# Smaller block products in the chunk scan, with earlier releases and moved side work in the expert loop of a hybrid decoder step

## Chip, cores and metric

One NeuronCore of a Trainium2 chip runs the whole kernel in one launch. The metric is device time in microseconds (us) of one execution; the kernel before takes 1165.14 us, the median of 3 runs (1164.94 to 1165.79).

## What is computed

One decoder layer for 336 tokens: 16 learned meta tokens and 256 prompt tokens, and 8 sample sequences of 8 tokens. A combined projection feeds an RWKV-7 time mixing (group A, 8 heads of 64) and a convolution module (group B); then comes a mixture of 32 experts, 4 per token, and a last norm. All arrays are float32.

```python
def step(s, inp):                      # wkv7_scan, per head, token after token
    r_t, w_t, k_t, v_t, kk_t, b_t = inp
    sa = jnp.einsum('bhvk,bhk->bhv', s, kk_t)
    s = s * w_t[:, :, None, :] - sa[..., None] * b_t[:, :, None, :] + v_t[..., None] * k_t[:, :, None, :]
    y = jnp.einsum('bhvk,bhk->bhv', s, r_t)
...
gt = jnp.minimum(xe @ w_gate[e] + b_gate[e], SWIGLU_LIMIT)
up = jnp.clip(xe @ w_up[e] + b_up[e], -SWIGLU_LIMIT, SWIGLU_LIMIT)
return ((up + 1.0) * gt * jax.nn.sigmoid(SWIGLU_ALPHA * gt)) @ w_down[e] + b_down[e]
```

The kernel runs the scan in chunks of 64 tokens: within a chunk the recurrence becomes a triangular system, so each of 48 head chunks (6 chunks of 8 heads) needs the inverse of a unit lower triangular 64x64 matrix.

## The kernel before

All engines run their own program, and semaphores order them. The program has three stages. The first (to about 131 us) does the projections and the convolution, and is not changed beyond one small mask. The second stage starts with the **scan** (`scan_sp`, `scan_pool`, `scan_act`, `scan_pe`, `scan_dve`) and goes on in the same block with the output projection, the router and the **expert loop**.

**The block inverses.** The masked scores lie in `SC`. VectorE inverts the 16x16 diagonal blocks; the results are turned into `Acol` and `ATcol`. ScalarE spreads `ATcol` into the transposed block diagonal `ATall`, VectorE spreads `Acol` into `A` (`spread_a`). Two levels then join blocks, 16 to 32 and 32 to 64, for four of the six chunks, in two halves p = 0 and 1 of 16 head chunks each. At each level TensorE multiplies the score matrix `Nm` by the transposed inverse (`level_g`), VectorE masks the product into `E` (`level`, 64x64), and TensorE multiplies by `A` (`level_a`); at the lower level it also makes the new transposed inverse. ScalarE copies each product out of PSUM. All are 64x64 by 64x64 products, written by `square` (L1271) and `square_crossed` (L1281); float32 products stand twice in the trace, so 16 products are 32 records. The five chunks of the prompt then run in order: L1312 and L1320 are the helpers `each` and `four_ways` of that part.

**GpSimd and SyncE.** GpSimd makes `Nm` from the scores, and later splits the gate and up biases into three bfloat16 parts (L1844 to L1848, after `e_ready` has reached 4, the last mask of the levels). SyncE issues nearly all DMAs in one order: twelve copies of the split biases (L1049, they wait for the split), `b_down`, sixteen stores of the sample states (L1058, four after each `sout_ready`), the kept rows, the router's weights, and then the expert weights.

**The weight stream.** Each of 32 experts has six *units* of 2 MB (two halves of gate, up and down), numbered k = 0, 1, 2 and on. Unit k goes into the slot k mod 8. `start_unit` (L1714) issues it when TensorE has counted `unit_used` up for unit k - 8. Slots 6 and 7 of the first round are free only when the output projection has read its weights. Units 8 and 9 are loaded in quarters, as TensorE uses the first two units (`first_quarter`).

**One expert on TensorE** (`body`): gate (units 6e and 6e + 1), up (two units), the sums of the expert before (`combine`, L2249), the gathered rows of the next expert (`next_rows`, L2133), the turned activations (`turn_act`), the turned selection (`turn_p`), the turned rows of the next expert (`turn(xg, 5)`, L2140), then down (two units). Units are multiplied in `product` (L2166). The first expert also turns the gates (L2307); the second expert's `combine` starts with six products that add `b_down` (L2244, `biased`). On VectorE `make_table`, a chain of some 35 small operations (L2478 to L2508) that lists blocks beyond an expert's 64 rows, stands between the first and the second expert; its result is read after the last expert. ScalarE's `take_rows` copies the gathered rows and `take_act` the turned activations.

Of the kernel before, what the change touches and what calls it, by code (L numbers as in the profile page):

```python
# [14 lines left out]
ALU = mybir.AluOpType  # L15
ACT = mybir.ActivationFunctionType
# [45 lines left out]
def build(nc, a):  # L62
    ctx = ExitStack()
    with ctx:
# [88 lines left out]
        sel2 = take(2, 32)  # L153
        cursor[0] = mixer_start + 16832
# [191 lines left out]
        with nc.Block() as block:  # L346
# [373 lines left out]
            def _(dve):  # L720
# [48 lines left out]
                V.tensor_scalar(same16, geq[:, 4, :], -1.0, 1.0, ALU.mult, ALU.add)  # L769
# [190 lines left out]
        def side_tile(v):  # L960
# [10 lines left out]
        E = [pair_tile(at_word(o, 512)) for o in (4736, 23424)]  # L971
        A = [pair_tile(at_word(20864 + 512 * p, 512)) for p in range(NP3)]
        AT = [pair_tile(at_word(22400 + 512 * p, 512)) for p in range(2)]
# [7 lines left out]
        ATall = at_word(22400, 16, 4, 16)  # L981
# [10 lines left out]
                 "g_done", "e_ready", "a_done", "at_done", "a_ready", "at_ready",  # L992
                 "kx_ready", "sz_done", "sz_read", "own_done", "w5_done", "wc5_ready", "u5_done", "un5_ready",
# [34 lines left out]
        G_BANK, AT_BANK = (7, 6), (4, 5)  # L1028
        A_BANK = {4: (2, 3), 5: (4, 2)}
# [32 lines left out]
        def scan_pool(pool):  # L1062
            T = nc.gpsimd
            T.memset(inv, 0.0).then_inc(S["inv_set"], 1)
# [3 lines left out]
            pool.wait_ge(S["bon_ready"], 1)  # L1068
            for p in range(2):
                pool.wait_ge(S["sc_read"], 2 * p + 2)  # L1070
                for q in range(2):
                    for i in range(2):
                        T.tensor_tensor(Nm[p][side(i), q], SC[side(i), 2 * p + q, :, i, 1, :],
                                        b2(identc[side(i)], NPAIR), ALU.subtract).then_inc(S["n_ready"], 1)
                        pool.wait_ge(S["n_ready"], 4 * p + 2 * q + i + 1)

        def scan_act(act):
# [45 lines left out]
            for p in range(2):  # L1123
                for b in range(4):
                    last = nc.scalar.activation(ATall[:, 8 * p:8 * p + 8, b, :], ATcol[:, 8 * p:8 * p + 8, :], ACT.Identity,
                                                scale=same16[:, 16 * b:16 * b + 1])
                last.then_inc(S["at0_ready"], 1)
# [3 lines left out]
            def level(l, p):  # L1131
                if l == 4:
                    act.wait_ge(S["at_done"], p + 1)
                    nc.scalar.copy(AT[p], bank2(AT_BANK[p])).then_inc(S["at_ready"], 1)
                act.wait_ge(S["a_done"], step(l, p))
# [1537 lines left out]
```

## Time and profile before

| | |
|---|---|
| median of 3 runs | 1165.14 us (1164.94 to 1165.79) |
| the profiled execution | 1165.45 us |
| its span | 1163.6 us, granted clock 0.999 |
| TensorE busy | 1122.2 us (96%) |
| VectorE busy | 529.1 us (45%) |
| ScalarE, GpSimd busy | 212.3 us (18%), 34.1 us (3%) |
| DMA | 430.00 MB, mean 370 GB/s |

The span is the time from the first to the last instruction that the profiler saw; 1.85 us lie around it. TensorE's rows are pipelined, so its busy share is not the share of its peak: a product that waits for nothing and one that fills the gap to the next both count as busy. What counts for the end is which wait ends last in each stage.

### The profile page before, as it was taken

How to read it: one execution, taken by the hardware profiler on the slowest of the kernel's cores; microseconds unless marked ns; L12 is line 12 of the kernel's file. 1: busy time of each engine (PE TensorE's matmuls, PEld its weight loads, DVE VectorE, ACT ScalarE, POOL GpSimd, SP SyncE). 2: the span in 40 equal slices, each digit the busy share in tenths (PEclk: the TensorE clock that was granted, in tenths of full speed). 3: DMA queues.
4: the chain of work that ended last, by engine and by line, in shares of the span. 5: the costliest groups of instructions: out<-in, count | busy, mean ns of one | idle time of the engine just before them, and what ended most of it. 6: DMA issues, size and time to landing. Idle time of an engine off the chain costs nothing.

```text
span 1163.6 us, 16613 instructions
## 1 busy us (share of the span) xinstructions
PE 1122.2 (96%) x6608; PEld 480.4 (41%) x6608; DVE 529.1 (45%) x1123; ACT 212.3 (18%) x433; POOL 34.1 (3%) x47
## 2 busy tenths in 40 slices
PE   9999999999999999999999999999999999999997
PEld 7666786643333333333333333333333333333332
DVE  6999965337333333333333333333333333333333
ACT  3265642221111111111111111111111111110012
POOL 0002412000000000000000000000000000000000
PEclk9999999999999999999999999999999999999999
DMA  9724006999999999999999999999999999999995
GB/s 247 214 86 179 20 16 175 429 392 415 417 427 427 429 428 430 427 429 427 430 429 427 430 427 430 428 429 427 430 427 429 430 426 430 429 429 427 429 421 204
DMA packets 58587, 430.00 MB, mean 370 GB/s; under 512 B 16670, under 2 KB 29390, under 8 KB 34220
## 3 DMA queue, kind: packets, MB, share of 16 engines
q1 hardware_dynamic: 58288, 428.84, 89.7%
q10 hardware_dynamic: 260, 0.61, 0.2%
q8 instruction: 27, 0.44, 0.2%
q14 instruction: 12, 0.10, 0.0%
HBM read 424.92 MB, written 4.48 MB: 369 GB/s over the span
## 4 chain that ended last, share of the span: by engine, by line
PE 53%; DMA 29%; DVE 4%; issue 1%; ACT 1%; DVEq 0%; ACTq 0%
PE bank L2166 35%; DMA ring<-in_w_up_dram 26%; PE bank L2133 5%; DMA arena<-in_w_up_dram 3%; PE bank L2140 2%; PE bank L2086 2%; PE bank L1734 2%; DVE arena L2536 1%; DVE arena L2560 1%; PE bank L1312 1%; PE bank L1271 1%; PE bank L2174 1%; PE bank L2192 1%; PE bank L1320 0%; PE bank L278 0%
## 5 line engine op out<-in xcount | busy, mean ns | idle before, releaser
L2166 PE MATMUL bank<-arena 128*64 128x512 f32 x1540 | 344.2, 594 | 11.4 <-DMA arena<-in_w_up_dram 11.2
L2166 PE MATMUL bank<-ring,arena 128*64 128x512 f32 x1532 | 342.2, 594 | 11.8 <-DMA ring<-in_w_up_dram 11.0
L2166 PEld LDWEIGHTS bank<-arena 128*64 128x64 f32 x1540 | 108.0, 136 | 225.8 <-issue 197.9
L2166 PEld LDWEIGHTS bank<-ring,arena 128*64 128x64 f32 x1532 | 108.0, 137 | 225.2 <-issue 198.0
L2560 DVE TENSOR_TENSOR arena<-arena,bank 128x512 f32<-128x512 f32 x180 | 110.0, 680 | 0.0
L2549 DVE SCALAR_TENSOR_TENSOR arena<-bank,arena 128x512 f32<-128x512 f32 x31 | 23.3, 751 | 182.0 <-ACT arena L1928 182.0
L2536 DVE TENSOR_SCALAR arena<-bank 128x512 f32<-128x512 f32 x31 | 21.4, 692 | 179.9 <-PE bank L2174 179.9
L610 PE MATMUL bank<-arena,ring 128*128 128x336 f32 x352 | 102.5, 447 | 0.3 <-DVE arena L751 0.3
L2133 PE MATMUL bank<-arena 128*64 128x512 f32 x372 | 86.7, 599 | 4.3 <-DVE arena L2560 0.6
L1904 ACT COPY arena<-bank 128x512 f32<-128x512 f32 x31 | 18.2, 587 | 354.3 <-PE bank L2133 354.3
L610 PEld LDWEIGHTS bank<-arena,ring 128*128 128x128 f32 x352 | 65.8, 189 | 34.2 <-issue 2.9
L2532 DVE TENSOR_SCALAR arena<-bank 128x512 f32<-128x512 f32 x31 | 21.4, 692 | 113.3 <-PE bank L2174 113.3
L2249 PE MATMUL bank<-arena 64*128 64x512 bf16 x540 | 63.7, 377 | 0.0
L1928 ACT ACTIVATE arena<-bank,arena 128x512 bf16<-128x512 f32 x31 | 21.3, 687 | 225.2 <-PE bank L2166 225.2
L812 DVE SCALAR_TENSOR_TENSOR arena<-ring,arena 128x336 f32<-128x336 f32 x120 | 61.4, 564 | 1.2
L1918 ACT ACTIVATE arena<-arena 128x512 f32<-128x512 f32 x32 | 20.2, 630 | 188.1 <-DVE arena L2532 182.5
L2140 PEld LDWEIGHTS bank<-arena 128*128 128x128 f32 x256 | 36.0, 210 | 27.4 <-DVE arena L2560 24.3
L2140 PE MATMUL bank<-arena 128*128 128x128 f32 x256 | 46.2, 302 | 1.1 <-DVE arena L2443 0.6
L2133 PEld LDWEIGHTS bank<-arena 128*64 128x64 f32 x372 | 24.8, 135 | 53.7 <-issue 52.0
L2249 PEld LDWEIGHTS bank<-arena 64*128 64x128 bf16 x540 | 25.6, 101 | 42.9 <-issue 19.0
L2534 DVE TENSOR_TENSOR arena<-arena 128x512 f32<-128x512 f32 x31 | 21.5, 693 | 21.6 <-ACT arena L1918 21.6
L2552 DVE TENSOR_TENSOR arena<-arena 128x512 bf16<-128x512 f32 x31 | 21.5, 693 | 21.2 <-ACT arena L1930 21.2
(387 smaller groups left out, 785.5 us busy)
## 6 DMA issues: line engine op xcount, KB each, us to landing
ring<-in_w_gate_dram SPq DMA_DIRECT2D x32, 2048.0 KB, 29.8
arena<-in_w_up_dram SPq DMA_DIRECT2D x32, 2048.0 KB, 32.8
arena<-in_w_gate_dram SPq DMA_DIRECT2D x32, 2048.0 KB, 29.9
arena<-in_w_down_dram SPq DMA_DIRECT2D x31, 2048.0 KB, 35.4
ring<-in_w_down_dram SPq DMA_DIRECT2D x31, 2048.0 KB, 35.4
ring<-in_w_up_dram SPq DMA_DIRECT2D x29, 2048.0 KB, 32.9
ring<-in_w_in_dram SPq DMA_DIRECT2D x11, 1024.0 KB, 8.4
ring<-in_w_up_dram SPq DMA_DIRECT2D x11, 512.0 KB, 7.3
```

The costliest lines, as they stand in the source:

```text
L610: mm = M.matmul(bank[:, n % 4, 0:NT], w[:, c, b * P:b * P + P], hT[:, c, :], start=(c == 0), stop=(c == KC - 1))
L812: V.scalar_tensor_tensor(dst, src, w, dst, ALU.mult, ALU.add).then_inc(R["conv_step"], 1)
L1734: mm = nc.tensor.matmul(bank[:, (d + 1) % 2, 0:NT], out_rows(cc)[:, P * d:P * d + P], zT[:, cc - 4, :], start=(cc == 4), stop=(cc == 7))
L2086: mm = M.matmul(bank[:, (d + 1) % 4, 0:NT], out_rows(cc)[:, P * d:P * d + P], yT[:, cc, :], start=(cc == 0), stop=(cc == 3))
L2133: mm = M.matmul(bank[64 * hb:64 * hb + 64, 5, :], sel[0:m, i, :], rows[0:m, i, 512 * hb:512 * hb + 512], start=(i == 0), stop=(i == 2))
L2140: mm = M.transpose(bank[:, b, m * P:m * P + P], src.rearrange("t (p q) -> t q p", q=4)[:, m, :], ident)
L2166: mm = M.matmul(bank[64 * hb:64 * hb + 64, b, :], tokens(cc), rows[:, 512 * hb:512 * hb + 512], start=(cc == 0), stop=(w3 == 2 and cc == K ...
L2249: mm = M.matmul(bank[0:m, CMB_BANKS[2 * i + hb], :], PT[64 * hb:64 * hb + 64, t0:t0 + m], y[64 * hb:64 * hb + 64, :], start=(y is y1 and n ...
L2534: V.tensor_tensor(sg, t1, sg, ALU.mult)
L2536: V.tensor_scalar(u1, bank[:, 1, :], LIMIT, -LIMIT, ALU.min, ALU.max).then_inc(F["mstep"], 1)
L2549: V.scalar_tensor_tensor(yr, bank[:, 2, :], gcol, y1, ALU.mult, ALU.subtract)\
L2560: V.tensor_tensor(o, o, bank[0:m, CMB_BANKS[k], :], ALU.add).then_inc(F["cmb_read"], 1)
```

## The change

- **Smaller products in the levels.** The 32-wide diagonal blocks of `Nm` alone are written, over zeros (eight operations on 32 rows instead of 64), so the lower level's first product takes a 32-column `AT0` and gives 32 columns; ScalarE makes `AT0` in four operations instead of eight. The transposed inverse is made for the upper half alone (32x32). The upper level is now two 32x32 products (`level5_x`, `level5_y`), and its result, the lower left quarter of `A`, is copied by ScalarE and VectorE together (`first_rows`, `second_rows`). The product with `A[2]` (`u5_done`) moves between the two.
- **GpSimd's split** of the biases waits for `at0_ready` 2 instead of `e_ready` 4.
- **Early releases.** Unit 12 is loaded in two halves, the first when half of unit 4 has been used. In the first expert the turned rows of the next one go between the two units of down, and the gates are turned after down; ScalarE copies the activations before the rows.
- **The table** is made after the second expert, not after the first.
- **The down biases** are added in the last group's first body (expert 30), not in the second expert's.

```diff
@@ scan_pool
+            T.memset(at_word(6720, 1024), 0.0).then_inc(S["n_zeroed"], 1)
...
-                for q in range(2):
-                    for i in range(2):
-                        T.tensor_tensor(Nm[p][side(i), q], SC[side(i), 2 * p + q, :, i, 1, :],
-                                        b2(identc[side(i)], NPAIR), ALU.subtract).then_inc(S["n_ready"], 1)
+                for i in range(2):
+                    for b in range(2):
+                        g, at = rows32(i, b), 32 * b
+                        T.tensor_tensor(Nm[p][g, :, :, at:at + 32], SC[g, 2 * p:2 * p + 2, :, i, 1, at:at + 32],
...
@@ scan_act
-                for b in range(4):
-                    last = nc.scalar.activation(ATall[:, 8 * p:8 * p + 8, b, :], ATcol[:, 8 * p:8 * p + 8, :], ACT.Identity,
+                for b in range(2):
+                    last = nc.scalar.activation(AT0[:, 8 * p:8 * p + 8, 16 * b:16 * b + 16], ATcol[:, 8 * p:8 * p + 8, :],
...
+            for p in range(2):
+                act.wait_ge(S["a_done"], 3 + p)
+                nc.scalar.copy(A[p][0:32].rearrange("p q j c -> p (q j) c")[:, :, 32:64], tiles(Y_BANK[p])[0:32])\
+                    .then_inc(S["first_rows"], 1)
@@ scan_pe
+            def level4_g(p):
...
+                        mm = M.matmul(tiles(G_BANK[p])[side(i), u, :], Nm[p][side(i), u // 4, u % 4, :],
+                                      AT0[side(i), 8 * p + u, :], start=True, stop=True)
...
+            def level4_a(p):
...
+                        mm = M.matmul(tiles(G_BANK[p], 256)[g, u, :], A[p][g, u // 4, u % 4, 0:32], E4[p][g, u, 0:32],
...
+                        mm = M.matmul(bank[side(i ^ (u % 2)), A_BANK[p] + u % 2, at:at + C], E4[p][side(i), u, :],
+                                      A[p][side(i), u // 4, u % 4, :], start=True, stop=True)
...
+            def level5_x(p):
...
+                        mm = M.matmul(bank[rows32(i ^ (u % 2), 1), X_BANK[p] + u % 2, at:at + 32],
+                                      SC[g, 2 * p + u // 4, u % 4, i, 1, 32:64], AT4[p][g, u, :], start=True, stop=True)
...
+            def level5_y(p):
...
+                        mm = M.matmul(tiles(Y_BANK[p])[rows32(i, 0), u, :], E5[p][g, u, :],
+                                      A[p][g, u // 4, u % 4, 32:64], start=True, stop=True)
...
@@ scan_dve
+            def second_level(p):
+                dve.wait_ge(S["g_done"], 3 + p)
+                V.tensor_scalar(tile_pairs(E5[p]), tile_banks(X_BANK[p], 32), -1.0, None, ALU.mult)\
+                    .then_inc(S["e_ready"], 1)
+
+            def second_rows(p):
+                dve.wait_ge(S["a_done"], 3 + p)
+                V.tensor_copy(A[p][64:96].rearrange("p q j c -> p (q j) c")[:, :, 32:64], tiles(Y_BANK[p])[64:96])\
+                    .then_inc(S["second_rows"], 1)
...
@@ SyncE
+                    if k == NSLOT + 4:
+                        w = unit_src(k // EU, k % EU)
+                        sp.wait_ge(first_half, 1)
+                        sp.dma_start(unit_tile(k)[:, 0:2, :], w[:, 0:2, :]).then_inc(half_landed, 16)
+                        sp.wait_ge(unit_used, UPRE + k - NSLOT + 1)
+                        sp.dma_start(unit_tile(k)[:, 2:4, :], w[:, 2:4, :]).then_inc(landed[k % NSLOT], 16)
...
@@ GpSimd
-                pool.wait_ge(S["e_ready"], 4)
+                pool.wait_ge(S["at0_ready"], 2)
@@ TensorE, body
-                        combine(before, biased=second)
+                        if second:
+                            pe.wait_ge(F["gt_ready"], 1)
+                        combine(before, biased=late)
...
-                    pe.wait_ge(F["xg_ready"], at(1, 3))
-                    turn(xg, 5).then_inc(F["x_done"], 1)
+
+                    def turn_next():
+                        pe.wait_ge(F["xg_ready"], at(1, 3))
+                        turn(xg, 5).then_inc(F["x_done"], 1)
+
                     if first:
+                        down(at, over, first=True, between=turn_next)
...
                 for r in range(PEEL, GROUP - 1):
-                    body(NGROUP - 1, r)
+                    body(NGROUP - 1, r, late=True)
@@ VectorE
-                body(0, 0, first=True)
+                for r in range(PEEL):
+                    body(0, r, first=(r == 0))
                 make_table()
-                for r in range(1, PEEL):
-                    body(0, r)
```

The order of TensorE's program in the two levels, before: L1271 and L1281 are the products of the levels, L1312 is `each` and L1320 `four_ways`; the row `64x64 x8` of L1312 after them is the product with `A[2]`, the rows after it are the prompt's first chunk.

```order
L1320 MATMUL bank<-ring,arena 64x64 x8
L1271 MATMUL bank<-arena 64x64 x128
L1281 MATMUL bank<-arena 64x64 x32
L1312 MATMUL bank<-arena 64x64 x8
L1320 MATMUL bank<-arena 64x64 x8
```

And after the change, where L1343 is `four_ways`, L1288 `level4_g`, L1298 and L1305 `level4_a`, L1317 `level5_x`, L1335 `each` and L1327 `level5_y`:

```order
L1343 MATMUL bank<-ring,arena 64x64 x8
L1288 MATMUL bank<-arena 64x32 x32
L1298 MATMUL bank<-arena 32x32 x16
L1305 MATMUL bank<-arena 64x64 x16
L1298 MATMUL bank<-arena 32x32 x16
L1305 MATMUL bank<-arena 64x64 x16
L1317 MATMUL bank<-arena 32x32 x32
L1335 MATMUL bank<-arena 64x64 x8
L1327 MATMUL bank<-arena 32x32 x32
L1343 MATMUL bank<-arena 64x64 x8
```

The count of products is the same, 160; 96 of them are now 32x32, and 32 give 32 columns instead of 64. The product with `A[2]` stands ahead of the last 32.

TensorE's first and second expert, before: from the first expert's selection (L2192) to the second one's rows (L2133). L2140 is a turned tile, L2307 the gates, L2166 units (8 products each), L2174 the gate and up biases, L2244 the down biases, L2249 the sums.

```order
L2192 MATMUL bank<-arena 128x80
L2140 MATMUL bank<-arena 128x128 x4
L2307 MATMUL bank<-arena 32x128 x4
L2307 MATMUL bank<-arena 32x80 x2
L2166 MATMUL bank<-arena 64x512 x8
L2166 MATMUL bank<-ring,arena 64x512 x16
L2166 MATMUL bank<-arena 64x512 x8
L2174 MATMUL bank<-arena 64x512 x2
L2166 MATMUL bank<-arena 64x512 x2
L2166 MATMUL bank<-ring,arena 64x512 x14
L2174 MATMUL bank<-arena 64x512 x2
L2244 MATMUL bank<-arena 128x512 x4
```

And after, where the same things have the lines L2245, L2189, L2365, L2219, L2227 and L2301 (the sums):

```order
L2245 MATMUL bank<-arena 128x80
L2219 MATMUL bank<-arena 64x512 x8
L2189 MATMUL bank<-arena 128x128 x4
L2219 MATMUL bank<-ring,arena 64x512 x8
L2365 MATMUL bank<-arena 32x128 x4
L2365 MATMUL bank<-arena 32x80 x2
L2219 MATMUL bank<-ring,arena 64x512 x8
L2219 MATMUL bank<-arena 64x512 x8
L2227 MATMUL bank<-arena 64x512 x2
L2219 MATMUL bank<-arena 64x512 x2
L2219 MATMUL bank<-ring,arena 64x512 x14
L2227 MATMUL bank<-arena 64x512 x2
```

Unit 4 is now the first thing after the selection, the turned rows and the gates stand behind units 4 and 5, and the sums of the second expert follow at once, without the down biases.

## Rows read from the trace of the kernel before

**Rows 1.** Windows: us, busy us of each engine (instructions), clock, DMA share, GB/s.

```profile
260.00:262.00 2.00, 2.00 (x12) 0.59 (x10) 0.00 (x0) 0.00 (x0) 0.00 (x0) 1.00 0.77 213
262.00:264.00 2.00, 2.00 (x12) 0.72 (x10) 0.00 (x0) 0.00 (x0) 0.00 (x0) 1.00 0.72 262
...
292.00:294.00 2.00, 2.00 (x12) 0.72 (x10) 0.00 (x0) 0.00 (x0) 0.00 (x0) 1.00 0.71 270
...
395.00:1100.00 705.00, 680.40 (x3447) 243.70 (x3445) 262.28 (x540) 77.06 (x124) 0.00 (x0) 1.00 1.01 428
```

**Rows 2.** SyncE's issues, timeline: start us, us, what, count.

```profile
165.50 8.94 SPq L1049 DMA_DIRECT2D arena<-arena  x12
...
196.94 0.84 SPq L1714 DMA_DIRECT2D ring<-in_w_gate_dram  x2
...
225.45 0.33 SPq L1714 DMA_DIRECT2D ring<-in_w_gate_dram  x1
...
260.51 0.33 SPq L1714 DMA_DIRECT2D arena<-in_w_gate_dram  x1
...
318.51 3.75 SPq L1714 DMA_DIRECT2D ring<-in_w_gate_dram  x2
```

**Rows 3.** Landing of the unit issued at 318.51 (KB each, us to landing).

```profile
ring<-in_w_gate_dram SPq DMA_DIRECT2D x1, 2048.0 KB, 11.3
```

**Rows 4.** TensorE's two levels and what follows, timeline.

```profile
152.35 7.90 PE L1271 MATMUL bank<-arena 64*64 64x64 f32 x256
...
162.54 0.46 PE L1320 MATMUL bank<-arena 64*64 64x64 f32 x16 [0.32 <-ACT arena L1140]
```

**Rows 5.** TensorE, timeline: sixteen records of full and of small products.

```profile
175.53 0.68 PE L1312 MATMUL bank<-arena 64*64 64x64 f32 x16
...
180.31 0.63 PE L1312 MATMUL bank<-arena 16*16 16x64 f32 x16
```

**Rows 6.** ScalarE's spreading of the turned inverses, timeline.

```profile
150.98 2.47 ACT L1125 ACTIVATE arena<-arena 128x128 f32<-128x128 f32 x8
```

**Rows 7.** GpSimd's split of the biases: the first of its five operations.

```profile
161.12 0.61 POOL L1844 CAST arena<-arena 128x512 bf16<-128x512 f32 x1 [20.45 <-DVE arena L1551]
```

**Rows 8.** TensorE, timeline of experts 0 to 2.

```profile
256.33 0.55 PE L2307 MATMUL bank<-arena 128*32 128x128 f32 x12
256.81 3.66 PE L2166 MATMUL bank<-arena 128*64 128x512 f32 x16
...
278.01 1.99 PE L2244 MATMUL bank<-arena 32*128 32x512 f32 x12
...
282.65 2.80 PE L2133 MATMUL bank<-arena 128*64 128x512 f32 x12 [0.61 <-DVE arena L2560]
...
286.87 10.53 PE L2166 MATMUL bank<-arena 128*64 128x512 f32 x48
...
308.07 2.12 PE L2249 MATMUL bank<-arena 64*128 64x512 bf16 x18
...
314.67 7.09 PE L2166 MATMUL bank<-ring,arena 128*64 128x512 f32 x32
```

**Rows 9.** ScalarE's copy of the first expert's turned activations.

```profile
255.63 0.59 ACT L1922 COPY arena<-bank 128x512 f32<-128x512 f32 x1
```

**Rows 10.** VectorE, timeline: the table's first and last operation, expert 1's last.

```profile
266.77 0.18 DVE L2478 TENSOR_SCALAR arena<-arena 128x32 f32<-128x32 f32 x1
...
277.88 0.20 DVE L2508 TENSOR_TENSOR arena<-arena 128x20 f32<-128x20 f32 x1
...
296.23 0.69 DVE L2552 TENSOR_TENSOR arena<-arena 128x512 bf16<-128x512 f32 x1 [0.68 <-ACT arena L1930]
```

**Rows 11.** TensorE, timeline of the last two experts.

```profile
1109.55 3.66 PE L2166 MATMUL bank<-arena 128*64 128x512 f32 x16 [1.25 <-DMA arena<-in_w_up_dram]
...
1133.54 0.39 PE L2174 MATMUL bank<-arena 96*64 96x512 bf16 x2
1134.05 3.66 PE L2166 MATMUL bank<-arena 128*64 128x512 f32 x16
```

More of the change, by code:

```diff
@@ L153, in build @@
         sel2 = take(2, 32)
+        half2 = take(2)
+        assert cursor[0] <= mixer_start + 16832
         cursor[0] = mixer_start + 16832
@@ new lines, in level4_a @@
+            def level4_a(p):
+                pe.wait_ge(S["e_ready"], p + 1)
+                pe.wait_ge(S["a0_ready"], p + 1)
+                for u in range(8):
+                    for i in range(2):
+                        g = rows32(i, 0)
+                        mm = M.matmul(tiles(G_BANK[p], 256)[g, u, :], A[p][g, u // 4, u % 4, 0:32], E4[p][g, u, 0:32],
+                                      start=True, stop=True)
+                mm.then_inc(S["at_done"], 1)
+                pe.wait_ge(S["old_read"], 3 + p)
+                for u in range(8):
+                    for i in range(2):
+                        at = C * (u // 2)
+                        mm = M.matmul(bank[side(i ^ (u % 2)), A_BANK[p] + u % 2, at:at + C], E4[p][side(i), u, :],
+                                      A[p][side(i), u // 4, u % 4, :], start=True, stop=True)
+                mm.then_inc(S["a_done"], 1)
@@ L1570, in scan_dve @@
             z_affine(0)
-            level(5, 0)
-            level(5, 1)
+            second_level(0)
+            second_level(1)
             def negated(p, q, b):
@@ L2141, in turn, with product @@
                     return mm
-                def product(at, k0, b, tokens, w3, over, final=False, first=False, early=False):
+                def product(at, k0, b, tokens, w3, over, final=False, first=False, early=False, between=None):
                     for u in range(2):
+                        if u and between:
+                            between()
                         k = EU * over[0] + k0 + u
@@ L2162, in product @@
                                 mm.then_inc(first_quarter, 1)
-                            if first and cc == 2:
+                            if first and k == 4 and c == 2:
+                                mm.then_inc(first_half, 1)
+                            if first and w3 == 0 and cc == 2:
                                 pe.wait_ge(F["x_ready"], 2)
@@ L2201, in gate_up, with down @@
                             early=early).then_inc(F["u_done"], 1)
-                def down(at, over, final=False):
+                def down(at, over, final=False, first=False, between=None):
                     if final:
@@ L2208, in down @@
                         pe.wait_ge(F["aT_ready"], at(1, 1))
-                    product(at, 4, 2, lambda cc: aT[:, cc % 4, cc // 4, :], 2, over, final)
+                    product(at, 4, 2, lambda cc: aT[:, cc % 4, cc // 4, :], 2, over, final, first=first, between=between)
                 def add_last(i):
@@ L2280, in last_body, with body @@
                     add_last(2)
-                def body(it, r, first=False, second=False):
+                def body(it, r, first=False, second=False, late=False):
                     at = counter(it, GROUP, r)
@@ L2309, in body @@
                         mm.then_inc(F["gt_turned"], 1)
-                    if not first:
+                    else:
+                        turn_next()
                         pe.wait_ge(F["cmb_read"], before(6, 4))
-                    down(at, over)
+                        down(at, over)
                 def over_body(it):
```

169 lines of the change are left out of this document (83 added, 86 removed).

## Prediction

> **What bounds the kernel now.** I read the windows first. From 395 to 1100 us the sixteen DMA engines are busy without rest at 428 GB/s [rows 1]. The expert weights are 32 x 6 units of 2048 KB (2.097 MB), so a unit takes 2.097 / 428 = 4.90 us and all 192 take 941 us, four fifths of the span. TensorE is faster than that: near the end it waits 1.25 us for a unit (1109.55) and starts a later one only 0.12 us after it was ready for it (1133.54 + 0.39 = 1133.93 against 1134.05) [rows 11]. From 1134.05 to the end of the span at 1163.6, 29.6 us, TensorE works off what has landed. So the end is the place of the weight stream, plus this tail. An engine that gets faster in the middle changes nothing. What counts is when the stream is let go, where it has holes, and what is added behind the last wait.
>
> Then I looked where the stream is not at its rate. Two holes are plain [rows 1]: 213 and 262 GB/s from 260 to 264 us, which is (215 + 166) x 2 / 428 = 1.8 us of lost transfer, and 270 GB/s from 292 to 294, which is 158 x 2 / 428 = 0.7 us. SyncE's issues [rows 2] say why: unit 12 is issued at 260.51, when TensorE has used unit 4, and by then the line before it is empty. Later the line is long: the unit issued at 318.51 lands 11.3 us later [rows 3], of which 4.9 are its own, so 6.4 us of other data stand before it.
>
> The same rows show the start. SyncE issues without a pause from 165.50, when the biases have been split, to 196.94, the first weights. But unit 6 leaves at 225.45 only, when the output projection frees its slot, and all later units wait for TensorE's use of earlier ones. I call a shift of TensorE before 225 us D; everything behind it in the first experts moves by D.
>
> **The change, part by part.**
>
> *The two levels (D).* They take 7.90 us for 256 records, 0.99 for a group of 32, and there are ten groups; the prompt's first chunk starts at 162.54, 10.2 us after the first product [rows 4]. The count stays. Four groups keep 64-wide weights and I leave them at 0.99. Six become 32x32. No row has both sides at 32. The upper bound is no change, 0.99; the lower is half, 0.49, if time goes with the side. The nearest rows: sixteen records with 16x16 weights and 64 columns take 0.63 against 0.68 for 64x64 [rows 5], so making the weights small alone saves nearly nothing. I read that as the 64 columns setting the time there, and take 0.60, near the lower end, because here both sides shrink. That is 6 x 0.39 = 2.3. The product today waits 0.32 us for ScalarE's copy [rows 4]; after the change two engines copy after the last product in its place, and one more copy stands between the two upper products, for which I take off 0.3. **D = 2.0**, with ends of -0.3 (no product is faster) and 2.7 (all half). The Trainium skill, TensorEngine Tiling (Array Packing), section Instruction Overhead, says that a matmul has some 60 cycles of overhead, so that one with 1 column takes as long as one with 60; and section Key Properties that a change of tiling mode drains the engine. At the clock of 1.00 that rows 1 show (2.4 GHz) 60 cycles are 25 ns, an estimate from that page: 0.80 for a group, and D would be 0.8.
>
> *Around the levels.* ScalarE's spreading of the turned inverses halves, from 2.47 [rows 6] to 1.2 us. TensorE's first level product starts at 152.35, when half of it is done already, so this is hidden and counts nothing; if the products before it were faster it would count 1.2. GpSimd's memset of 1024 columns and the eight cut-up subtractions are hidden too: GpSimd stands idle for 20.45 us before the split [rows 7].
>
> *The split.* It starts at 161.12 [rows 7] and SyncE goes on at 165.50, so it takes 4.4 us. It may now start when the four spreads are done, 150.98 + 1.2 = 152.2, and end at 156.6. SyncE then has 9 us more, but meets waits for the sample states, which move by D alone, so I put the first weights at about 189 instead of 196.94, 8 us earlier. What it is worth: six units take 29.4 us, and unit 6 moves by D alone, to 223.5. Today the line is still full then; now it is about empty. The lead goes into a pause at 223 us. I count **0**, with ends of 0 and +1.5 of gain (the line that today is still before unit 6).
>
> *Unit 4 first, and half of unit 12 early.* ScalarE's copy of the activations ends at 255.63 + 0.59 = 256.22 [rows 9], and unit 4 starts at 256.81 behind the turned rows and gates [rows 8]. Freed of them it starts 0.5 earlier. Half of its 3.66 us later, at 258.1, half of unit 12 may leave, the rest at 259.9, against 260.51. The stream comes back about 1.5 us after an issue into an empty line [rows 1, 2]; with 2.4 us of warning for the first half the hole of **1.8** closes. Ends: 0.6 (only the later half counts) and 1.8. The gates (0.55 [rows 8]) now stand before units 6 to 9, which come 0.5 later; units 13 to 17 are issued by these with several us of line before them, so this costs nothing there.
>
> *Expert 1 without the biases and the table.* From its sums to its down it takes 286.87 - 278.01 = 8.86 us; expert 2 takes 314.67 - 308.07 = 6.60 [rows 8]. It saves 2.26, less the 0.5 above: unit 10 starts 1.75 earlier, and the hole at 292 closes: **0.7**, ends 0 and 0.7.
>
> *The table, later.* It takes 278.08 - 266.77 = 11.3 us [rows 10]. It now starts after expert 1's last VectorE operation, 296.92 - 1.75 = 295.2, and ends at 306.5. Today TensorE's down starts 286.87 - 278.08 = 8.8 us after the table's end, with VectorE as the last wait (0.61) [rows 8]; so unit 16 starts at 315.3 instead of 314.67, 0.6 later, and all less D. Behind VectorE then stand expert 2's activations, its sums and TensorE's next rows. Unit 24 leaves at 318.51 + 0.6 - 2.0 = 317.1. The stream has gained 2.0 + 1.8 + 0.7 = 4.5 by then, so the line before unit 24 is 6.4 - 4.5 + 1.4 = 3.3 us, more than the 1.5 that it needs. I take **0.3** for uneven engines; ends 0 and 1.5.
>
> *The biases in expert 30.* The six products take 1.99 us [rows 8] wherever they stand. At 1109.55 TensorE waits 1.25 us, but that wait is ahead of them: they come after unit 183 and before unit 184, and from there to 1134.05 only 0.12 is left [rows 11]. So they push the tail by **1.8**; ends 0 and 2.0.
>
> **Sum.** The stream comes 2.0 + 0 + 1.8 + 0.7 - 0.3 = 4.2 us earlier, the tail 1.8 later: 2.4 us less. The profiled execution took 1165.45, so 1163.05; it lies 0.3 over the median of 1165.14, on which I predict: **1162.7 us**. A measurement of this kernel can tell about 0.2%, 2.3 us, from no change, so the forecast lies on that edge.
>
> **Rivals.**
>
> *Small products are not faster.* Then a group stays between 0.80 and 0.99, D is between -0.3 and 0.8, and the stream gains 2.5: 1165.14 - 2.5 + 1.8 = 1164.4. For it: the rows with one small side, which save 7%. Against: there the other side was still 64. It is what the page's rule on overhead would give. Chance 0.22.
>
> *The late biases are free*, because TensorE makes good 1.8 us between the last units, or the pieces of the last units land late enough anyhow. Then 1162.7 - 1.8 = 1160.9. Against: the 0.12 us. Chance 0.12.
>
> *The table makes the new hole*, and the time ends above the old one. VectorE is one engine; if the chain of small operations, run while expert 2 waits, holds unit 16 back by more than 3.3 - 1.5 = 1.8 us over my 315.3, each further us is a hole in the stream. At 5 us over it the stream keeps 4.2 - 3.2 = 1.0, and with the biases the kernel is 0.8 slower: 1165.9. It is slower than before from 4.2 us on. For it: the table already holds expert 1 by more than 2 us. Against: today the delay after its end is only 8.8 us in all. Chance 0.10.
>
> **Numbers.** The forecast has 0.50; 0.06 is left for other ways, both sides alike. The forecast's own range, with half of D's spread, is 1161.2 to 1164.2, and some 0.28 of its 0.50 lies below 1162.8, where faster by 0.2% begins. With 0.12 for the free biases, 0.03 of the rivals' edges and 0.03 of the rest this makes 0.46 faster. Over 1167.5 lie the table's far end and the rest, 0.07; 0.47 remain for no difference. The range reaches from the free biases with a D of 2.7 (1160.2) to the table's hole (1166.0).
>
> **What will show it.** TensorE's two levels: 64 records of `level5_x` and 64 of `level5_y` at 0.6 a group, and the first chunk's product about 160.5. SyncE's first weights near 189 and a pause of the stream near 223. No hole at 260 and 292; a window under 400 GB/s near 319 would be the table. The gap between the sums and the next rows in expert 2 should be VectorE's. At the end the biases' 1.99 us should stand right before unit 184 with no wait on a DMA from there on. I am wrong if the stream in the windows from 395 on is no earlier by 3 to 5 us, if the first chunk starts after 162, or if TensorE waits for a unit after the late biases.

## The result and the profile after

The changed kernel takes 1166.53 us (median of 20 runs, 1162.88 to 1168.49); the kernel before, run beside it, 1164.74 us (20 runs). The ratio is 1.0014, 95% interval 1.0008 to 1.0020: 1.6 us slower, where 2.4 us less were forecast, and 0.5 us over the upper end of the range. The profiled execution took 1166.35 us, its span is 1164.4 us.

TensorE's timeline of the two levels; the last row is the prompt's first chunk going on:

```profile
152.26 2.01 PE L1288 MATMUL bank<-arena 64*64 64x32 f32 x64
154.20 0.69 PE L1298 MATMUL bank<-arena 32*32 32x32 f32 x32
154.82 0.69 PE L1305 MATMUL bank<-arena 64*64 64x64 f32 x32
...
156.89 1.03 PE L1317 MATMUL bank<-arena 32*32 32x32 f32 x64
157.84 0.68 PE L1335 MATMUL bank<-arena 64*64 64x64 f32 x16
158.46 1.00 PE L1327 MATMUL bank<-arena 32*32 32x32 f32 x51
161.03 0.52 PE L1327 MATMUL bank<-arena 32*32 32x32 f32 x13 [1.57 <-issue]
161.48 0.71 PE L1343 MATMUL bank<-arena 64*64 64x64 f32 x16
...
162.54 1.12 PE L1335 MATMUL bank<-arena 128*64 128x64 f32 x16
```

The products are faster: 64 records of `level5_x` stand between 156.89 and 157.84, 0.48 us for a group of 32, against 0.99 [rows 4]. But in the middle of `level5_y` TensorE stands still for 1.57 us, with no wait that the profile could name ("issue"), and what follows is slow: 1.12 us for a product that took 0.69 before. The first chunk starts 1.06 us earlier (161.48 against 162.54 [rows 4]); 5 us later nothing of it is left, since the second chunk starts at 167.05 in this trace and at 167.06 in that of before. Unit 0, before and after:

```profile
237.94 7.09 PE L2166 MATMUL bank<-ring,arena 128*64 128x512 f32 x32 [0.32 <-issue]
237.92 7.09 PE L2219 MATMUL bank<-ring,arena 128*64 128x512 f32 x32 [0.32 <-issue]
```

Windows of the same trace (us, busy us of PE, PEld, DVE, ACT, POOL, granted clock, DMA share, GB/s):

```profile
160.00:164.00 4.00, 2.97 (x73) 2.79 (x75) 0.85 (x2) 0.74 (x2) 0.00 (x0) 0.64 0.19 44
164.00:168.00 4.00, 3.91 (x130) 3.32 (x127) 2.60 (x6) 1.13 (x3) 0.00 (x0) 0.93 0.24 56
220.00:230.00 10.00, 10.00 (x60) 6.24 (x61) 1.97 (x8) 3.72 (x9) 0.00 (x0) 1.00 0.79 295
...
260.00:262.00 2.00, 2.00 (x12) 1.02 (x14) 0.69 (x1) 0.00 (x0) 0.00 (x0) 1.00 0.92 381
262.00:264.00 2.00, 2.00 (x12) 0.44 (x7) 0.00 (x0) 0.00 (x0) 0.00 (x0) 1.00 1.01 426
292.00:294.00 2.00, 2.00 (x12) 0.62 (x10) 0.75 (x1) 0.69 (x1) 0.00 (x0) 1.00 0.99 418
...
311.00:315.00 4.00, 3.54 (x10) 1.16 (x12) 3.32 (x6) 0.00 (x0) 0.00 (x0) 0.57 1.01 430
320.00:326.00 6.00, 6.00 (x30) 2.08 (x28) 0.74 (x1) 0.69 (x1) 0.00 (x0) 1.00 0.73 253
```

The holes at 260 and 292 [rows 1] are closed, as forecast. A new one stands from 320 to 326. And TensorE's clock, 1.00 in all windows of [rows 1], is at 0.64 and 0.93 behind the idle time in `level5_y`, and at 0.57 from 311 to 315: stretches at the lower level (1.2 GHz) among others at 2.4. The clock that was not granted adds up to 4 x (0.36 + 0.07) = 1.7 us and 4 x 0.43 = 1.7 us. Less of it was time: the first stretch took the 1.06 us of lead, and in the second the next rows took 4.41 - 2.80 = 1.6 us longer.

The second stretch has a wait in front of it. VectorE (the table's first and last operation, the sums of expert 2), and TensorE in expert 2 and at the end:

```profile
295.27 0.17 DVE L2538 TENSOR_SCALAR arena<-arena 128x32 f32<-128x32 f32 x1
...
306.38 0.19 DVE L2568 TENSOR_TENSOR arena<-arena 128x20 f32<-128x20 f32 x1
...
310.65 3.67 DVE L2620 TENSOR_TENSOR arena<-arena,bank 128x512 f32<-128x512 f32 x6
```

```profile
306.51 2.12 PE L2301 MATMUL bank<-arena 64*128 64x512 bf16 x18
311.46 4.41 PE L2182 MATMUL bank<-arena 128*64 128x512 f32 x12 [2.83 <-DVE arena L2620]
...
317.41 7.09 PE L2219 MATMUL bank<-ring,arena 128*64 128x512 f32 x32
...
1108.98 3.66 PE L2219 MATMUL bank<-arena 128*64 128x512 f32 x16 [1.24 <-DMA arena<-in_w_up_dram]
...
1112.78 1.99 PE L2296 MATMUL bank<-arena 32*128 32x512 f32 x12
1114.70 2.12 PE L2301 MATMUL bank<-arena 64*128 64x512 bf16 x18
...
1120.97 7.09 PE L2219 MATMUL bank<-ring,arena 128*64 128x512 f32 x32
...
1134.98 3.61 PE L2219 MATMUL bank<-arena 128*64 128x512 f32 x16
```

TensorE waits 2.83 us for VectorE's sums, which come late because the table holds VectorE until 306.6; the next rows then take 4.41 us instead of 2.80, and unit 16 starts at 317.41 instead of 314.67 [rows 8]. At the end unit 183 starts 0.57 us earlier than before (1108.98 against 1109.55 [rows 11]), and unit 184 1.22 us later (1120.97 against 1119.75), whose row of before is:

```profile
1119.75 7.09 PE L2166 MATMUL bank<-ring,arena 128*64 128x512 f32 x32
```

SyncE's issues (start us, us, what) and the landings of units 12 (second half), 18, 23 and 24, issued at 259.95, 289.01, 306.40 and 321.25 (KB each, us to landing):

```profile
157.77 9.07 SPq L1068 DMA_DIRECT2D arena<-arena  x12
...
190.93 1.51 SPq L1753 DMA_DIRECT2D ring<-in_w_gate_dram  x2
...
225.44 0.33 SPq L1753 DMA_DIRECT2D ring<-in_w_gate_dram  x1
...
258.23 0.33 SPq L1837 DMA_DIRECT2D arena<-in_w_gate_dram  x1
```

```profile
arena<-in_w_gate_dram SPq DMA_DIRECT2D x1, 1024.0 KB, 7.7
arena<-in_w_gate_dram SPq DMA_DIRECT2D x1, 2048.0 KB, 8.9
arena<-in_w_down_dram SPq DMA_DIRECT2D x1, 2048.0 KB, 16.5
ring<-in_w_gate_dram SPq DMA_DIRECT2D x1, 2048.0 KB, 7.9
```

So unit 12 lands at 267.7, unit 18 at 297.9, unit 23 at 322.9, unit 24 at 329.2. Before, they landed at 270.8 (260.51 + 10.3), 300.5 (290.57 + 9.9), 324.9 (307.96 + 16.9) and 329.8 (318.51 + 11.3): the stream is 3.1 us ahead, then 2.6, then 2.0, and after the hole of the table 0.7.

### The profile page after: what moved, and what is told of

The parts are those of the page before. It is cut to its first block, busy times and chain, and to the rows that moved or that the text cites. A ratio compares the mean times of both kernels' runs of the same rounds, so it can differ in the third digit from the quotient of the medians.

```text
span 1164.4 us, 16617 instructions
## 1 busy us (share of the span) xinstructions
PE 1122.2 (96%) x6608; PEld 479.9 (41%) x6608; DVE 529.8 (45%) x1126; ACT 210.2 (18%) x429; POOL 35.6 (3%) x48
## 4 chain that ended last, share of the span: by engine, by line
PE 58%; DMA 24%; DVE 5%; issue 2%; ACT 1%; DVEq 0%; ACTq 0%
PE bank L2219 40%; DMA arena<-in_w_up_dram 24%; PE bank L2182 6%; PE bank L2189 2%; PE bank L2135 2%; PE bank L1773 2%; DVE arena L2596 1%; DVE arena L2620 1%; PE bank L1335 1%; PE bank L2227 1%; PE bank L2245 1%; PE bank L1343 0%; PE bank L280 0%; PE bank L1215 0%; PE bank L1190 0%
## 5 line engine op out<-in xcount | busy, mean ns | idle before, releaser
L2219 PE MATMUL bank<-arena 128*64 128x512 f32 x1540 | 344.1, 594 | 10.4 <-DMA arena<-in_w_up_dram 9.9
L2219 PE MATMUL bank<-ring,arena 128*64 128x512 f32 x1532 | 342.2, 594 | 10.5 <-DMA ring<-in_w_up_dram 9.7
L2219 PEld LDWEIGHTS bank<-arena 128*64 128x64 f32 x1540 | 108.4, 136 | 224.0 <-issue 198.6
L2219 PEld LDWEIGHTS bank<-ring,arena 128*64 128x64 f32 x1532 | 107.9, 137 | 222.4 <-issue 198.1
L2301 PE MATMUL bank<-arena 64*128 64x512 bf16 x540 | 63.7, 377 | 0.0
L2189 PEld LDWEIGHTS bank<-arena 128*128 128x128 f32 x256 | 35.9, 210 | 28.2 <-DVE arena L2620 23.5
L2189 PE MATMUL bank<-arena 128*128 128x128 f32 x256 | 46.2, 302 | 1.1 <-DVE arena L2503 0.6
L2301 PEld LDWEIGHTS bank<-arena 64*128 64x128 bf16 x540 | 25.6, 101 | 42.9 <-issue 19.0
```

What stands on the lines that cost most here:

```text
L2189: mm = M.transpose(bank[:, b, m * P:m * P + P], src.rearrange("t (p q) -> t q p", q=4)[:, m, :], ident)
L2219: mm = M.matmul(bank[64 * hb:64 * hb + 64, b, :], tokens(cc), rows[:, 512 * hb:512 * hb + 512], start=(cc == 0), stop=(w3 == 2 and cc == K ...
L2301: mm = M.matmul(bank[0:m, CMB_BANKS[2 * i + hb], :], PT[64 * hb:64 * hb + 64, t0:t0 + m], y[64 * hb:64 * hb + 64, :], start=(y is y1 and n ...
```

## Experiments

Two theories stood against each other after this. **A**: three separate losses, each at its place: TensorE runs out of loaded instructions in `level5_y` and then runs at half clock, the table makes a wait, half clock and a hole, and the late biases push the tail. **B**: the losses of the scan or the table are something else (a slower product, a code load), or they share one slack. The runs, with the ratio to the kernel before beside them (all against 29 or 35 runs of it; 11 or 12 runs each, but a single one of `more_products`):

| kernel | median us | ratio, 95% interval |
|---|---|---|
| old_scan | 1165.82 | 1.0005, 0.9995 to 1.0015 |
| table_in_two | 1164.82 | 1.0002, 0.9994 to 1.0011 |
| bias_in_wait | 1165.18 | 1.0005, 0.9995 to 1.0016 |
| filler | 1165.67 | 1.0006, 0.9996 to 1.0015 |
| late_release | 1165.23 | 1.0008, 0.9999 to 1.0016 |
| bias_second | 1166.00 | 1.0015, 1.0004 to 1.0025 |
| three_cures | 1162.93 | 0.9987, 0.9978 to 0.9996 |
| three_cures_again | 1162.55 | 0.9979, 0.9970 to 0.9989 |
| cures_old_scan | 1163.67 | 0.9995, 0.9984 to 1.0005 |
| cures_late_release | 1163.47 | 0.9991, 0.9980 to 1.0002 |
| cures_late_split | 1162.67 | 0.9985, 0.9975 to 0.9994 |
| more_products | 1170.26 | one run |

The changed kernel was not run again beside them. It is known from its own 20 runs (1.0014), beside which the kernel before took 1164.74 us; in the three sets of the table it took 1164.86 (the first four rows), 1164.36 (`late_release`, `bias_second`, `three_cures`, `more_products`) and 1164.21. Where a time is set against the changed kernel below, the difference of the ratios stands beside that of the medians.

The single cures lie within one microsecond of each other, and their intervals all overlap with the changed kernel's. Their places in the trace say more than their times; the times are clear where all three stand together.

**Why TensorE stands still in `level5_y`.** With 64 instructions more ahead of the place:

```diff
-            level4_g(0)
+            level4_g(0, 2)
...
-                for u in range(8):
+                for u in list(range(8)) * times:
```

> The changed kernel with the first product of level 4 for one half made twice: 16 products more (32 records, 64 instructions with their weight loads), 0.5 us more of TensorE, the same result. Theory A (the idle time in level5_y is a lack of loaded instructions, so it stands at a fixed count of instructions): it starts 64 instructions earlier in the program, after 19 records of level5_y instead of 51, at the same time of the clock as before (some 7.2 us after the first level product), and the first chunk starts 0.5 us later than in the changed kernel. Rival B (a wait on another engine's result, or on a bank): it stays after 51 records, and shrinks by 0.5 us.

TensorE's timeline:

```profile
154.43 2.94 PE L1288 MATMUL bank<-arena 64*64 64x32 f32 x96
...
161.45 0.50 PE L1327 MATMUL bank<-arena 32*32 32x32 f32 x19
163.93 1.39 PE L1327 MATMUL bank<-arena 32*32 32x32 f32 x45 [1.98 <-issue]
```

The idle time stands after 19 records of `level5_y`, 32 records (64 instructions with their weight loads) earlier than in the changed kernel. It is at a fixed count of instructions and not at a place of the program, so no result of another engine and no bank is waited for. In the four other traces that leave the scan as changed it stands after 51 records again, and lasts 1.30 to 1.85 us. The profile's page counts the loads of code as an own queue ("q8 instruction: 27"), and the trace has their packets, 16 KB each: one ran from 158.35 to 159.80 in the changed kernel and one from 161.70 to 162.64 here, and TensorE went on 1.23 and 1.28 us after its end. In all eleven traces with this idle time it went on 1.23 to 1.47 us after the end of such a load. That the loads are what TensorE waits for is the reading that fits; no run made the loads faster. The wait was 1.98 us here, and the 45 records behind it ran at half clock, so the chunk came 1.6 us later behind the first product and not 0.5.

**The half clock behind it.** Long products in the place of the idle time:

```diff
@@ level5_y
                 for u in range(8):
+                    if p == 1 and u == 4:
+                        for hb in range(2):
+                            M.matmul(bank[64 * hb:64 * hb + 64, 7, 0:NT], ident[:, 0:64], kkT[:, hb, :], start=True, stop=True)
                     for i in range(2):
```

> The changed kernel with two long products (64 weights, 336 columns, some 1.3 us together) put into the second half of level5_y, just ahead of the place where TensorE stood idle for 1.57 us without a wait. They write a free bank, so the result is the same. Theory A (TensorE runs out of instructions there, because the small products use them up faster than they are loaded, and falls to half clock because it stands idle): the idle time shrinks to 0.3 us, no stretch at half clock follows, the first chunk's product still starts at 161.5 but the next ones run at full speed, unit 0 starts about 1.0 us earlier, and the time falls by up to 1 us. Rival B (the clock falls because the products are small, not because TensorE stands idle): the stretch at half clock stays, the chunk starts later than 161.5. Rival C (the idle time is a wait on another engine): the idle time stays 1.57 us beside the two products and the chunk starts 1.3 us later.

TensorE's timeline, and windows of the trace:

```profile
158.66 0.95 PE L1330 MATMUL bank<-arena 32*32 32x32 f32 x48
159.54 0.78 PE L1327 MATMUL bank<-arena 128*64 128x336 f32 x3
160.96 0.50 PE L1327 MATMUL bank<-arena 128*64 128x336 f32 x1 [0.65 <-issue]
161.39 0.44 PE L1330 MATMUL bank<-arena 32*32 32x32 f32 x16
161.76 0.46 PE L1346 MATMUL bank<-arena 64*64 64x64 f32 x16
```

```profile
160.00:164.00 4.00, 3.35 (x106) 2.64 (x105) 1.00 (x3) 1.13 (x3) 0.00 (x0) 1.00 0.19 45
164.00:168.00 4.00, 3.91 (x135) 3.25 (x132) 2.85 (x7) 0.75 (x2) 0.00 (x0) 1.00 0.20 45
```

The same small products, with 0.65 us of idle time: the clock stays at 1.00, and unit 0 starts 1.1 us earlier than in either kernel (236.86). The idle time stands behind 48 + 3 = 51 records of `level5_y` again; the long ones fill part of the wait. In the four other traces with the long products unit 0 starts between 237.06 and 238.34, so 1.1 us is the best of five. Over all traces the idle time in the levels was 1.30 us or more in six, and half clock followed in six; it was 0.92 or less in five, and followed in none. Rival B falls: the small products run at 1.00 here, and in the changed kernel up to the idle time. But the five traces are those with the long products, so whether the shorter idle time or the long work beside it keeps the clock up is not separated. The 2.8 us that TensorE waits for the table were followed by half clock in five of seven traces, this one not among them; the waits of some 1.24 us for units, 14 to 17 to a trace, in none, nor were the 1.26 us at 131 that every trace has. The Trainium skill, TensorE: Matmul & The Clock Gate, section What's actually happening, says that the clock follows how busy TensorE has been and that the watching runs on freely, not from the kernel's start; five of seven at the same place agrees.

**The old scan.** The levels of the kernel before, in the changed kernel and later in the one with all cures:

```diff
-            level4_g(0)
...
-            level5_y(1)
+            level_g(4, 0)
...
+            level_a(5, 1)
```

> The changed kernel with the scan of the kernel before (64x64 products in both levels); the split of the biases stays early and the expert loop is the changed one. Theory A (the smaller products gained 1.06 us, and the idle 1.57 us in level5_y and the half clock behind it took all of it): the levels end where they ended before, no stretch under clock 1.00 between 150 and 170, unit 0 still starts at 237.9, and the time is that of the changed kernel within 0.5 us, so about 1166 us, with less spread from run to run. Rival B (the small products cost time that the profiled run does not show, for example in runs with a longer stretch at half clock): the time falls by 1 us or more.

> The kernel with the cures, but with the scan of the kernel before (64x64 products in both levels, no long products between). Theory A (with its idle time filled the smaller scan is worth the 1.06 us that the instruction supply leaves of it): 0.8 to 1.1 us more than the kernel with the three cures. Rival B (the smaller products are worth nothing in any case): no change.

Without cures the old scan is 0.7 us under the changed kernel (1.0 by the ratios), within both intervals. That lies between the 0.5 us that A allows and the 1 us that B asks for: the smaller products gain nothing there, and whether they cost something stays open. Unit 0 starts at 239.42 and not at 237.9, since the levels begin 1.8 us later in this trace (154.12); from their first product to the chunk it takes 10.2 us, as before. With cures the old scan is 1.1 us over the kernel that keeps the smaller one (1163.67 against 1162.55, beside each other), what A expected, though these intervals overlap. Both traces have a stretch at half clock near 145, ahead of the levels and with no idle time over 0.3 us between 132 and it, as four others have; what sets that one off stays open.

**The table.**

```diff
-                for r in range(PEEL):
-                    body(0, r, first=(r == 0))
-                make_table()
+                table = make_table()
+                body(0, 0, first=True)
+                next(table)
+                body(0, 1)
+                list(table)
...
                     link(V.tensor_tensor(exc, src, extra, ALU.subtract))
+                    yield
```

> The changed kernel with the table cut in two: its first 3.0 us after the first expert, in VectorE's idle time, the other 8.3 us after the second. Theory A (the table held VectorE until 306.6, TensorE waited 2.83 us in expert 2, fell to half clock for 3.4 us, and the stream got a hole near 320): VectorE reaches the activations of expert 2 at 304.4 instead of 307.3 and is in time for the up product's end at 306.5; TensorE's next rows start near 308.8 at clock 1.00, unit 16 starts near 313.5 instead of 317.4, unit 24 leaves near 317.3, the windows near 320 stay at 428 GB/s, and the time falls by 1.3 to 2.5 us. Rival B (the hole near 320 is the code load of that moment): the hole stays and the time does not change.

TensorE's timeline and a window of the trace:

```profile
307.49 2.12 PE L2301 MATMUL bank<-arena 64*128 64x512 bf16 x18
309.74 2.80 PE L2182 MATMUL bank<-arena 128*64 128x512 f32 x12
...
314.08 7.09 PE L2219 MATMUL bank<-ring,arena 128*64 128x512 f32 x32
```

```profile
320.00:326.00 6.00, 6.00 (x30) 2.08 (x28) 1.93 (x5) 1.30 (x2) 0.00 (x0) 1.00 1.01 429
```

No wait, full clock, no hole: A, and 1.7 us under the changed kernel (1.4 by the ratios). Rival B falls, since code is loaded there all the same (at 317.7, in the changed kernel at 320.2).

**The biases.** Into a wait, and back into the second expert:

```diff
@@ TensorE, body
-                    gate_up(at, over, first=first, early=first or second)
+                    gate_up(at, over, first=first, early=first or second,
+                            between=(lambda: biases(before)) if late else None)
```

> The changed kernel with the six products of the down biases moved from the sums of expert 30 to the place between the two units of its up, where TensorE waits 1.24 us for unit 183. Theory A (the late biases push the tail by what no wait takes up): the wait vanishes, unit 183 starts 0.75 us later than now, everything behind it comes 1.24 us earlier, and the time falls by 1.2 us. Rival B (the last pieces of the stream set the end, not TensorE): a wait for a piece appears behind it and the time does not change.

```profile
1107.39 1.99 PE L2295 MATMUL bank<-arena 32*128 32x512 f32 x12
1109.30 3.66 PE L2219 MATMUL bank<-arena 128*64 128x512 f32 x16
...
1119.50 7.09 PE L2219 MATMUL bank<-ring,arena 128*64 128x512 f32 x32
```

The rows are TensorE's in expert 30. The wait is gone, no other appears behind it, and from the start of the products to unit 184 it takes 12.1 us, where the changed kernel needs 13.2 from the end of unit 182 (1107.7) to there. A again, 1.35 us in the median (1.0 by the ratios).

```diff
-                        combine(before, biased=late)
+                        combine(before, biased=second)
...
-                    body(NGROUP - 1, r, late=True)
+                    body(NGROUP - 1, r)
```

> The changed kernel with the six products of the down biases back in the second expert, all else as changed. Theory A (the late biases cost the tail 1.2 to 1.5 us, and in the second expert they delay the release of unit 18 by 2 us, of which the stream feels 0.3 to 0.7): the rows of the last two experts stand about 1 us earlier, a window under 400 GB/s comes back near 292, and the time falls by 0.5 to 1.2 us. Rival B (the hole near 292 becomes the larger loss): the time rises.

This missed: by the ratios there is no change (1.0015 against 1.0014). The window from 290 to 300 falls to 367 GB/s, against 423 in the changed kernel. In the trace unit 183 starts 0.96 us later than there (1109.94) and unit 184 0.82 earlier (1120.15). How much of the 0.96 is the hole is not shown, since this trace also has a stretch at half clock near 145 and starts unit 0 1.06 us later. By these runs the move out of the second expert neither paid nor cost; the wait in front of unit 183 takes the products up.

**All three cures**, twice, and two parts of the change undone in them:

> The changed kernel with the table in two, the down biases between the units of expert 30's up, and the two long products in level5_y, all three together. Theory (each cures a loss of its own place: half clock and idle time in the scan 1.0 us, the table's hole 1.3 to 1.9, the biases behind the last wait 1.2): the gains add up, 3 to 4 us under the changed kernel, 1162.5 to 1163.5 us and clearly under the kernel before; in the trace unit 0 near 235.8, no stretch at half clock between 150 and 320, no window under 420 GB/s near 320, and no idle time of TensorE over 0.7 us between 132 and the first wait for a unit. Rival (they share one slack: an earlier stream is lost again in the pauses that come first, or at the end): less than 2 us under the changed kernel.

> The kernel with the three cures once more, beside the next three, each of which undoes one part of the change in it. Expected as before: 1162.9 us, ratio to the kernel before 0.998 to 0.9995.

1162.93 and 1162.55 us: by the ratios 1.5 and 2.4 us under the kernel before, both intervals clear of 1, and by the medians 3.6 and 4.0 under the changed kernel. The gains add up (1.7 + 1.35 + 0.9 = 3.95 for each alone, by the medians; by the ratios 3.4 alone against 3.1 and 4.1 together). Each of these differences is uncertain by about 1 us, so a small shared slack is not excluded. Two places came out otherwise than expected: unit 0 started at 237.38 and 238.34 and not near 235.8, and the first trace has 0.92 us of idle time in the levels, the second a stretch at half clock near 145. This is the version that beats both kernels. Over its 23 runs the mean granted clock is 0.997 to 0.999; over the 20 of the changed kernel it is 0.996 or less in 16, and the one run at 0.999 took 1162.88 us.

```diff
-                    if k == NSLOT + 4:
+                    if k < 0:
...
-                        down(at, over, first=True, between=turn_next)
+                        turn_next()
...
+                        down(at, over)
```

> The changed kernel without its early releases: unit 12 is loaded in one piece when unit 4 has been used, and the first expert's turned rows and gates stand ahead of its down again, with ScalarE's copies in the old order. Table, biases, scan and split stay changed. Theory A (the releases close the hole at 260 for 2.3 us): the windows from 260 to 264 fall back to 210 to 270 GB/s, unit 12 lands near 270.8 instead of 267.7, and as the hole of the table takes part of the stream's lead anyway, the time rises by 1 to 2.3 us over the changed kernel. Rival B (what is gained at 260 is lost in the table's hole in any case): no change.

> The kernel with the cures, but without the early releases (unit 12 in one piece, turned rows and gates ahead of the first expert's down). In the changed kernel undoing them did not cost anything, since the hole behind the table took the gain. Theory A (with the table's hole gone the stream keeps what the releases give at 260): 1.5 to 2.3 us more than the kernel with the three cures, and the last pieces land as much later. Rival B (the releases are worth nothing, the early stream makes up for it elsewhere): within 0.5 us.

The window of each trace from 262 to 264 is back at 246 and 254 GB/s. In the changed kernel undoing the releases costs nothing (1.0008 against 1.0014), as rival B has it. B's reason, that the hole behind the table takes the gain, is not shown: the window from 320 to 326 moves 392 GB/s instead of 253, but in the five other traces with the releases and the uncut table it moves 287 to 399. With the cures it costs 0.9 us, about half of what A wanted, and the intervals overlap: what the releases are worth stays between 0 and 2 us.

```diff
-                pool.wait_ge(S["at0_ready"], 2)
+                pool.wait_ge(S["e_ready"], 4)
```

> The kernel with the cures, but with GpSimd's split waiting for the last mask of the levels again. Theory A (the lead of some 4 to 6 us that the early split gives the first weights is lost in the pause of the stream at 223 to 235, before unit 6 is free): first weights near 195, no change of the time beyond 0.4 us. Rival B (less data in front of unit 6 lets the stream keep part of the lead): 0.5 to 1.5 us more than the kernel with the three cures.

The split starts at 158.48, the first weights at 196.09, and the window from 220 to 230 moves 424 GB/s instead of 342; the time is within 0.2 us of 1162.55. The lead is lost in the pause, as forecast.

## Why the prediction was wrong

- **The split**, forecast 0: right. First weights at 190.93 (forecast 189), unit 6 at 225.44 as before [rows 2], 295 GB/s in the pause.
- **The hole at 260**, forecast 1.8: closed, worth 3.1 at unit 12. The sum took the missing bytes of the window; the unit landed later than these say. 0.5 of it was gone again by unit 18.
- **The hole at 292**, forecast 0.7: closed; worth little where the stream's lead is concerned (3.1 at unit 12, 2.6 at unit 18).
- **The late biases**, forecast 1.8 on the tail: right. 1.22 + 0.57 = 1.79 at unit 184. Of this 0.29 came back, since before TensorE stood 0.29 us behind the gate and up biases of expert 31, not only the 0.12 that was read from starts and ends.
- **D**, forecast 2.0: failed, measured 0.0 at unit 0 (237.92 against 237.94). The step that time goes with the side was right for `level5_x` (0.48 for a group that took 0.99) and about my 0.60 for the 32x32 groups of `level4_a` (0.62); the 64x64 groups between these took 0.71, which the sum left at 0.99. Without the idle time the first chunk would stand 1.06 + 1.57 = 2.6 us earlier, even over my 2.0. What failed is the silent step that TensorE can be fed at that pace. The level products need two instructions to a record; at 15 ns a record (0.48 / 32) they outrun their supply, by the reading above. So 1.57 went there, and 1.06 to the clock. The rival "small products are not faster" has this D in its span (-0.3 to 0.8) by a wrong mechanism, and its time, 1164.4, is 2.1 us too low. Of the page of the Trainium skill that it named (TensorEngine Tiling (Array Packing), section Instruction Overhead) the trace does not bear out the prediction's estimate of 25 ns from record to record: 15 ns were measured.
- **The table**, forecast 0.3: failed in size. Its end was right (306.57, forecast 306.5), and the rival named the mechanism. But unit 16 came at 317.41, 2.1 us over my 315.3 (D counted at 0): 1.6 of it is the clock (4.41 - 2.80), which no term had. Unit 24 left at 321.25 into a line that was nearly empty, and the lead fell from 2.0 to 0.7, so it cost 1.3. VectorE's chain behind the table was priced well: from the table's end to the next rows it took 306.57 to 311.46, 4.89 us, against 4.57 before (278.08 to 282.65 [rows 8]). What the price left out is what TensorE does meanwhile. Before, the 1.99 us of biases stood in front of its wait, and 0.61 was left [rows 8]; the change takes the biases away, so it waited 2.83 us, and the half clock came behind that.
- **The sum.** Stream 0.6 earlier instead of 4.2, tail 1.5 later instead of 1.8: 0.9 later at unit 188, and the span is 0.8 longer. The cases were priced one at a time, each with the others as forecast. That D fails and the table bites together was in no case, and that is what happened; the range ended 0.5 us short. Of the signs of being wrong one came, the stream that is not 3 to 5 us earlier; the first chunk started before 162 all the same, since its lead was lost only behind it.

## What to carry to other kernels

Before small instructions are made smaller, count them. Here the 64x64 products ran at 0.99 / 64 = 15 ns an instruction without a gap, and the smaller ones, at half of that, ran into one; long work put between them cost nothing. A piece of work that is moved away may have been the cover of a wait; look what the engine would then wait for, and count the clock behind the gap as well as the gap. And price the cases together, not only one by one, when several lean on the same lead of a stream.

## What the runs showed that was not expected

TensorE stood still 1.3 to 2.0 us at a fixed count of instructions, as it seems for want of them, in a kernel whose page shows it 96% busy. Each such gap was followed by a stretch at half clock (1.06 us of time in the changed kernel), while none followed the 0.65 to 0.92 us in the traces with long products. And the same 2.8 us of waiting lowered the clock in five traces of seven, which fits much of the scatter between runs: at a mean granted clock of 0.994 the changed kernel took 1166.85 to 1168.49 us, at 0.997 to 0.999 1162.88 to 1165.25. It is not all of the scatter: the kernel before, at 0.997 to 0.999, took 1162.78 to 1168.64 us in one set of 35 runs.
